# Late weights issued by SyncE among the ring units, constants left to GpSimd

## The chip, the cores and the metric

The kernel runs on all 8 cores of one Trainium2 chip (trn2), the same program on each. A time is the device time of the slowest core in microseconds. The engines of a core are TensorE (PE, with its weight loads as PEld), VectorE (DVE), ScalarE (ACT), GpSimd (POOL) and SyncE (SP), which only issues transfers. Each core has 16 DMA engines; transfers that SP issues run in the hardware queue q1, those of GpSimd in the software queue q0.

## The reference, cut to what matters

Two transformer blocks one after the other on 256 tokens of width 1024, in float32. The change touches the stages from the first block's feed-forward on.

```python
def first_block(x, mem, ...):
        h = rms_norm(x, norm_mix_g[l])
        x = x + hybrid_mixer(h, w_in[l], ...)          # convolution branch and sparse attention
        h = rms_norm(x, norm_x_g[l])
        x = x + cross_attention(h, mem, xq_w[l], xkv_w[l], xo_w[l])
        h = rms_norm(x, norm_ffn_g[l])
        x = x + swiglu(h, ffn_in_w[l], ffn_out_w[l])   # silu(a) * b, D_FF = 2816
    return rms_norm(x, final_norm_g)

def second_block(x, ...):
        proj = h @ w_in[layer]                         # u_a, v_a, q, k, v of 512 columns each
        a_out = spatial_gating(gelu(u_a), gelu(v_a), ...)
        b_out = dilated_attention(q, k, v)
        x = x + mix @ w_out[layer]
        x = x + peer(rms_norm_2(x, norm2_g[layer]), w_query[layer], sub_keys[layer], expert_u[layer], expert_v[layer])
    return rms_norm_2(x, final_norm_g)

def peer(xn, w_query, sub_keys, expert_u, expert_v):   # per token: 8 heads, each picks 16 of 16384 experts
        q = xb @ w_query; s = q . sub_keys; two top-16 lists, top 16 of their sums -> e, softmax g
        act = gelu(einsum('td,thkd->thk', xb, expert_u[e]))
        return einsum('thk,thkd->td', g * act, expert_v[e])
```

## The kernel before

Weights come as a stream of 179 units, each 128 partitions by 1024 float32 values (512 KB). A ring of four slots holds them: SyncE loads unit u into `ring_raw`, ScalarE rounds it to `ring_hi` (L1263), VectorE makes the rest `ring_lo` (L1737), and TensorE multiplies the parts with the parts of the activations. SyncE's loop has one load per unit (L1120), which waits for `lo_ready`, that is, until VectorE has split unit u − 4. ScalarE rounds unit u when it has landed and TensorE has finished unit u − 4 (`unit_done`). Each engine runs its own program in the order in which it is written; a wait holds everything behind it on that engine.

The stages stand in the list `STAGES`: the mixer's projections, cross attention, then `ffn` with 66 units (101 to 166), then `k2` (167 to 170), `va` (171 to 174) and `v2` (175 to 178) of the second block. The feed-forward list `FFN` has groups of four `up` units (two column chunks of the gate and the value) and one `first` unit of the down projection's first half (eight pairs of matmuls in each, L462 and L464 for `up`, L882 and L883 for down); its last eleven units are the `second` half. Each core takes its own 32 tokens for queries and the output, and 208 rows of all.

Beside the ring there are 32 late weight loads of 512 KB into 16 slots of the tile `late` (`in_late`), for the own-token projections: `q2` in slots 0 to 3, `ua` 4 to 7, `wout2` 8 to 15, and in a second round the 16 slots of the expert queries. Slots 10 to 15 share memory with the hidden values of the feed-forward stage, so these wait for the `second` units that read them last. Sixteen constants of the second block (`wsT`, `rope`, `lnv`, the gains and so on, some of them one row broadcast to all partitions) go to `const2_in`, for which TensorE and VectorE wait in the second block. Both kinds are issued by GpSimd: late load n of the first ten waits for the rounding of unit 101 + 4 + 3n and for the end of unit 100 + 3n, with one or two constants behind it; the next six wait for the units in `LAST_LATE`; the second round waits for the first round's readers (`own_projected`, `wout2_done`). Behind them in GpSimd's program stand the 64 gathers of expert rows (L1252), 512 KB each into the same 16 slots. SyncE, after the last ring unit, issues four small loads of the last gain (L1138) and at the end the store.

At the end of the feed-forward stage VectorE adds the last column chunks to the residual (L2009, L2010) and TensorE's first unit of the second block (L544) reads the result. In the `v2` stage ScalarE copies and normalises the value path of the spatial gating (L1649 to L1663) between two roundings, VectorE finishes it (L2212 to L2218), and TensorE mixes it (L1002) between units 177 and 178.

Of the kernel before, what the change touches and what calls it, by code (L numbers as in the profile page):

```python
# [30 lines left out]
KC = D // P  # L31
RING = 4
# [17 lines left out]
HALVES = PH // GROUPS  # L50
# [33 lines left out]
def build(nc, stream, late_d, eu_d, ev_d, xT_d, memT_d, cols_d, dw_d, onehot_d, relb_d, pos_d, w1_d, w2_d, ident_d,  # L84
          lnv_d, rope_d, rope_own_d, wsT_d, bs_d, lc_d, skT_d, g2_d, fg_d, xr_d, gf_d, perm_d, alike_d, unfold_d, steps_d, out_d):
    ctx = ExitStack()
    with ctx:
# [119 lines left out]
        late = at(8192, SLOTS, D)  # L207
# [193 lines left out]
        def ffn_unit(*key):  # L401
            return U["ffn"] + FFN.index(key)

        def chunk_landed(eng, c):
# [711 lines left out]
        def _(sp):  # L1116
            def load(u, slot, guarded):
                if guarded:
                    sp.wait_ge(lo_ready, u - RING + 1)
                sp.dma_start(raw[:, slot, :], stream[u]).then_inc(landed[slot], 16)  # L1120
# [8 lines left out]
            for u in range(1, RING):  # L1129
                load(u, u, False)  # L1130
            for u in range(RING, UNITS):
                if u - RING in RAW:
                    sp.wait_ge(unit_done, u - RING + 1)
                load(u, u % RING, True)


# [9 lines left out]
        def _(pool):  # L1146
# [69 lines left out]

            LAST_LATE = [ffn_unit("second", 2) + 1, ffn_unit("second", 7) + 1] + [U["k2"] + k for k in (1, 3, 4, 5)]
            constants = ((wsT, wsT_d), (rope, rope_d), (rope_own, rope_own_d), (bs, bs_d), (lc, lc_d), (skT[:], skT_d),
# [4 lines left out]
            for n in range(FC - 1):  # L1223
                if n < 10:
                    pool.wait_ge(hi_ready, U["ffn"] + 5 + 3 * n)
                if n == 0:
                    pool.wait_ge(norm_sum, 3)
                if n < LATE_UNITS:

                    pool.wait_ge(unit_done, U["ffn"] + 3 * n if n < 10 else LAST_LATE[n - 10])  # L1230
                    pool.dma_start(late[:, n, :], late_d[n]).then_inc(late_in[n // 4], 16)  # L1231
                for k in (n, n + 6) if 4 <= n < 10 else (n,) if n < 4 else ():
                    dst, src = constants[k]
                    pool.dma_start(dst, src).then_inc(const2_in, 16)
            for n in range(HALVES * KC):
                if n < LATE["wout2"]:
                    pool.wait_ge(own_projected, n // 4 + 1)
                else:
                    pool.wait_ge(wout2_done, (n - LATE["wout2"]) // 4 + 1)
                pool.dma_start(late[:, n, :], late_d[LATE_UNITS + n]).then_inc(late_in[n // 4], 16)  # L1240

# [1261 lines left out]
```

## Time and profile before

| what | value |
|---|---|
| median of 3 runs | 747.37 us (746.44 to 751.5) |
| profiled execution, its own time | 740.33 us |
| its span on the slowest core, core 4 | 738.4 us |
| spans of all cores | 723.4 to 738.4 us |
| busy on core 4: PE, DVE, ACT, POOL | 633.3, 558.6, 364.5, 125.3 us |
| DMA traffic of core 4 | 157.30 MB, mean 213 GB/s |
| chain that ended last, by engine | PE 42%, DVE 18%, DMA 18%, ACT 8%, POOL 8%, issue 4% |

The profile is of one execution on its slowest core; the span is the time from the core's first instruction to its last. Busy time is that of an engine's own instructions; waiting and issuing transfers do not count. The chain follows the work back from the last instruction, at each step to what released it. A time from issue to landing is that of one transfer, from the issuing instruction to the last of its 16 completions.

### The profile page before, as it was taken

How to read it: one execution, taken by the hardware profiler on the slowest of the kernel's cores; microseconds unless marked ns; L12 is line 12 of the kernel's file. 1: busy time of each engine (PE TensorE's matmuls, PEld its weight loads, DVE VectorE, ACT ScalarE, POOL GpSimd, SP SyncE). 2: the span in 40 equal slices, each digit the busy share in tenths (PEclk: the TensorE clock that was granted, in tenths of full speed). 3: DMA queues.
4: the chain of work that ended last, by engine and by line, in shares of the span. 5: the costliest groups of instructions: out<-in, count | busy, mean ns of one | idle time of the engine just before them, and what ended most of it. 6: DMA issues, size and time to landing. Idle time of an engine off the chain costs nothing.

```text
span 738.4 us, 12246 instructions; the slowest of 8 cores (723.4 to 738.4 us)
## 1 busy us (share of the span) xinstructions
PE 633.3 (86%) x4586; PEld 538.9 (73%) x4586; DVE 558.6 (76%) x1305; ACT 364.5 (49%) x746; POOL 125.3 (17%) x166
## 2 busy tenths in 40 slices
PE   7799999999999999999999989999999986322425
PEld 6699999888888748999999988989997753100001
DVE  3679998999999978877649978799766856774242
ACT  4554544588787546456547544465457452210001
POOL 2020030000000000001101112000000213787640
PEclk9799999999999999999999999999999998555555
DMA  8765598344433246754435999977757858999992
GB/s 231 243 169 172 174 238 292 120 162 138 130 123 117 97 148 228 229 170 127 159 122 171 286 276 290 291 234 246 216 174 257 283 179 293 329 315 334 329 325 105
DMA packets 44027, 157.30 MB, mean 213 GB/s; under 512 B 5440, under 2 KB 5920, under 8 KB 43584
## 3 DMA queue, kind: packets, MB, share of 16 engines
q1 hardware_dynamic: 26832, 95.17, 40.5%
q0 software_dynamic: 17136, 61.34, 26.5%
q8 instruction: 37, 0.61, 0.3%
q14 instruction: 22, 0.18, 0.1%
HBM read 155.28 MB, written 0.16 MB: 211 GB/s over the span
## 4 chain that ended last, share of the span: by engine, by line
PE 42%; DVE 18%; DMA 18%; ACT 8%; POOL 8%; issue 4%; another core or an unknown queue 0%; POOLq 0%; SPq 0%; DVEq 0%; ACTq 0%
DMA ring_raw<-in_stream 13%; POOL arena L1252 8%; DVE ring_lo L1737 8%; PE bank L455 6%; PE bank L456 5%; PE bank L457 5%; PE bank L462 5%; DMA arena<-in_ev,arena 4%; PE bank L496 4%; ACT ring_hi L1263 3%; DVE arena L1812 3%; PE bank L464 2%; ACT arena L1407 2%; PE bank L488 1%; PE bank L760 1%
## 5 line engine op out<-in xcount | busy, mean ns | idle before, releaser
L1737 DVE TENSOR_TENSOR ring_lo<-ring_raw,ring_hi 128x1024 fp32r<-128x1024 f32 x167 | 203.2, 1222 | 71.9 <-ACT ring_hi L1263 71.8
L1263 ACT ACTIVATE ring_hi<-ring_raw 128x1024 fp32r<-128x1024 f32 (+1 forms) x179 | 176.6, 996 | 92.8 <-DMA ring_raw<-in_stream 59.2
L455 PE MATMUL bank<-operand_parts,ring_hi 128*128 128x256 f32 (+1 forms) x536 | 156.1, 291 | 2.1 <-DVE ring_lo L1737 1.0
L456 PE MATMUL bank<-operand_parts,ring_hi 128*128 128x256 f32 (+1 forms) x536 | 152.1, 284 | 0.0
L457 PE MATMUL bank<-operand_parts,ring_lo 128*128 128x256 f32 (+1 forms) x536 | 151.9, 283 | 0.0
L462 PE MATMUL bank<-operand_parts,ring_hi 128*128 128x416 f32 x416 | 129.3, 374 | 4.7 <-DVE ring_lo L1737 4.7
L455 PEld LDWEIGHTS bank<-operand_parts,ring_hi 128*128 128x128 f32 x536 | 103.5, 193 | 11.1 <-DVE ring_lo L1737 5.7
L464 PE MATMUL bank<-operand_parts,ring_lo 128*128 128x208 f32 x416 | 107.7, 259 | 0.0
L456 PEld LDWEIGHTS bank<-operand_parts,ring_hi 128*128 128x128 f32 x536 | 103.7, 193 | 0.5 <-issue 0.2
L457 PEld LDWEIGHTS bank<-operand_parts,ring_lo 128*128 128x128 f32 x536 | 103.6, 193 | 0.0
L1812 DVE SCALAR_TENSOR_TENSOR arena<-arena 128x256 f32<-128x256 f32 x240 | 101.0, 479 | 1.5 <-ACT arena L1355 0.7
L1107 PE MATMUL bank<-arena 128*32 128x256 f32 x256 | 34.6, 634 | 67.1 <-DMA arena<-in_ev,arena 64.8
L462 PEld LDWEIGHTS bank<-operand_parts,ring_hi 128*128 128x128 f32 x416 | 78.8, 190 | 7.1 <-DVE ring_lo L1737 6.0
L464 PEld LDWEIGHTS bank<-operand_parts,ring_lo 128*128 128x128 f32 x416 | 80.2, 193 | 0.1
L1107 PEld LDWEIGHTS bank<-arena 128*32 128x32 f32 x256 | 6.5, 140 | 95.1 <-DMA arena<-in_ev,arena 90.7
L2358 DVE CUSTOM_DVE_ANT_0 arena<-arena 128x1024 f32<-128x1024 f32 x32 | 38.9, 1224 | 41.6 <-DMA arena<-in_eu,arena 29.0
L1704 ACT ACTIVATE arena<-arena,second_stats 128x4 f32<-128x4 f32 x8 | 2.4, 298 | 80.8 <-DVE arena L2358 79.5
L1231 POOL DMA_DIRECT2D arena<-in_late x16 | 8.7, 542 | 191.6 <-ACT ring_hi L1263 85.0
L1252 POOL DMA_INDIRECT arena<-in_ev,arena x32 | 36.9, 1152 | 12.2 <-issue 8.8
L1407 ACT ACTIVATE arena<-arena,row_max 128x128 f32<-128x128 f32 (+1 forms) x96 | 37.6, 395 | 2.4 <-DVE row_max L1837 2.4
L1252 POOL DMA_INDIRECT arena<-in_eu,arena x32 | 34.6, 1081 | 18.7 <-issue 9.5
L882 PE MATMUL bank<-hidden_by_late,ring_hi 128*128 128x416 f32 x96 | 29.4, 368 | 1.0 <-DVE ring_lo L1737 1.0
(398 smaller groups left out, 1080.2 us busy)
## 6 DMA issues: line engine op xcount, KB each, us to landing
ring_raw<-in_stream SPq DMA_DIRECT2D x178, 512.0 KB, 4.6
arena<-in_late POOLq DMA_DIRECT2D x32, 512.0 KB, 8.8
arena<-bias_rows POOLq DMA_DIRECT2D x8, 384.0 KB, 4.5
arena<-in_memT SPq DMA_DIRECT2D x4, 256.0 KB, 5.1
arena<-in_xT POOLq DMA_DIRECT2D x1, 1024.0 KB, 8.2
arena<-in_xr POOLq DMA_DIRECT2D x1, 1024.0 KB, 13.9
arena<-in_w POOLq DMA_DIRECT2D x2, 512.0 KB, 17.3
arena<-in_memT POOLq DMA_DIRECT2D x1, 1024.0 KB, 5.2
```

The lines of the kernel that those rows point to most:

```text
L455: pe.matmul(out, wh, xh, start=start, stop=False, **kw)
L456: pe.matmul(out, wh, xl, start=False, stop=False, **kw)
L457: return pe.matmul(out, wl, xh, start=False, stop=stop, **kw)
L462: pe.matmul(bank[b][:, 0:2 * N], w_hi[:, slot, c0], own_parts[:, c, :, :].rearrange("p a n -> p (a n)"), start=c == 0, stop=False, skip_gr ...
L464: return pe.matmul(bank[b][:, 0:N], w_lo[:, slot, c0], own_hi[:, c, :], start=False, stop=c == KC - 1, skip_group_check=True)
L1107: m = pe.matmul(bank[0][j * OWN:(j + 1) * OWN, 0:2 * P], spread_coef[:, n, :], slots[:, slot, j * 2 * P:(j + 1) * 2 * P], start=False, sto ...
L1252: pool.indirect_dma_start(slots[:, g % SLOTS, :], None, eu_d if kind == "up" else ev_d, bass.IndirectOffsetOnAxis(ap=expert[:, n:n + 1], a ...
L1263: act.activation(w_hi[:, slot, 0:n], raw[:, slot, 0:n], ACT.Copy).then_inc(hi_ready, 1)
L1407: ins = act.activation(v, v, ACT.Exp, bias=mx[:, s, k:k + 1], scale=-1.0, accum_out=sums[:, s, k:k + 1])
L1737: dve.tensor_tensor(w_lo[:, slot, 0:n], raw[:, slot, 0:n], (raw if n == 1 else w_hi)[:, slot, 0:n].bitcast(F32), ALU.subtract)\
L1812: dve.scalar_tensor_tensor(cacc[:, c, :], vconv[:, c, k:k + S], dw[:, c, k:k + 1], cacc[:, c, :], ALU.mult, ALU.add)\
L2358: dve.tensor_tensor_reduce(slots[:, slot, :], slots[:, slot, :], x3_gained, 1.0, 0.0, ALU.mult, ALU.add, dots[:, n:n + 1])\
```

## The change

SyncE issues all 32 late loads, in its own queue of ring loads. The first ten stand in front of the loads of units 106, 111, ... 151, each behind a wait for the end of unit u − 5 (the first of them for the third `norm_sum` too); late loads 10 to 15 stand in front of units 163, 168, 172, 174, 175 and 176, with the same waits as before. The second round of sixteen comes after the last ring load. GpSimd keeps the constants, in the same order, now spaced by five units: constant n waits for the end of unit 100 + 5n.

```diff
+        LATE_AT = [U["ffn"] + 5 * n + 1 for n in range(10)] + [ffn_unit("second", 2) + 1, ffn_unit("second", 7) + 1] + [U["k2"] + k for k in (1, 3, 4, 5)]
...
             for u in range(RING, UNITS):
+                for n in range(LATE_UNITS):
+                    if LATE_AT[n] == u - RING:
+                        sp.wait_ge(unit_done, LATE_AT[n])
+                        if n == 0:
+                            sp.wait_ge(norm_sum, 3)
+                        sp.dma_start(late[:, n, :], late_d[n]).then_inc(late_in[n // 4], 16)
                 if u - RING in RAW:
                     sp.wait_ge(unit_done, u - RING + 1)
                 load(u, u % RING, True)
+            for n in range(HALVES * KC):
+                if n < LATE["wout2"]:
+                    sp.wait_ge(own_projected, n // 4 + 1)
+                else:
+                    sp.wait_ge(wout2_done, (n - LATE["wout2"]) // 4 + 1)
+                sp.dma_start(late[:, n, :], late_d[LATE_UNITS + n]).then_inc(late_in[n // 4], 16)
...
-            LAST_LATE = [ffn_unit("second", 2) + 1, ffn_unit("second", 7) + 1] + [U["k2"] + k for k in (1, 3, 4, 5)]
...
             for n in range(FC - 1):
                 if n < 10:
-                    pool.wait_ge(hi_ready, U["ffn"] + 5 + 3 * n)
+                    pool.wait_ge(unit_done, U["ffn"] + 5 * n)
                 if n == 0:
                     pool.wait_ge(norm_sum, 3)
-                if n < LATE_UNITS:
-
-                    pool.wait_ge(unit_done, U["ffn"] + 3 * n if n < 10 else LAST_LATE[n - 10])
-                    pool.dma_start(late[:, n, :], late_d[n]).then_inc(late_in[n // 4], 16)
                 for k in (n, n + 6) if 4 <= n < 10 else (n,) if n < 4 else ():
                     dst, src = constants[k]
                     pool.dma_start(dst, src).then_inc(const2_in, 16)
-            for n in range(HALVES * KC):
-                if n < LATE["wout2"]:
-                    pool.wait_ge(own_projected, n // 4 + 1)
-                else:
-                    pool.wait_ge(wout2_done, (n - LATE["wout2"]) // 4 + 1)
-                pool.dma_start(late[:, n, :], late_d[LATE_UNITS + n]).then_inc(late_in[n // 4], 16)
```

SyncE before, from the third ring load to the loads of the last gain; a row is a run of like instructions with what they wait for, and L1120 is the ring load.

```order
L1120 DMA ring_raw<-in_stream 128x1024 x2
L1120 DMA ring_raw<-in_stream 128x1024 [waits lo_ready,unit_done] x2
L1120 DMA ring_raw<-in_stream 128x1024 [waits lo_ready] x57
L1120 DMA ring_raw<-in_stream 128x1024 [waits lo_ready,unit_done] x10
L1120 DMA ring_raw<-in_stream 128x1024 [waits lo_ready] x106
L1138 DMA arena<-in_fg 32x256 x4
```

The 106 loads in one run are those of units 73 to 178, with nothing between them. SyncE now, from the same ten raw units to the second late load (L1122 is the ring load, L1139 a late load of the first round):

```order
L1122 DMA ring_raw<-in_stream 128x1024 [waits lo_ready,unit_done] x10
L1122 DMA ring_raw<-in_stream 128x1024 [waits lo_ready] x33
L1139 DMA arena<-in_late 128x1024 [waits norm_sum,unit_done]
L1122 DMA ring_raw<-in_stream 128x1024 [waits lo_ready] x5
L1139 DMA arena<-in_late 128x1024 [waits unit_done]
```

After 33 ring loads (units 73 to 105) the first late load stands in front of unit 106, and then one after every five ring loads up to unit 151; twelve ring loads lie between late loads 9 and 10, five between 10 and 11. SyncE now at the end of the ring, from late load 15 to the store (L1148 are the late loads of the second round):

```order
L1139 DMA arena<-in_late 128x1024 [waits unit_done]
L1122 DMA ring_raw<-in_stream 128x1024 [waits lo_ready] x3
L1148 DMA arena<-in_late 128x1024 [waits own_projected] x8
L1148 DMA arena<-in_late 128x1024 [waits wout2_branch_done] x8
L1152 DMA arena<-in_fg 32x256 x4
L1156 DMA out_rows<-arena 128x256 [waits last_out]
```

The last three ring loads, units 176 to 178, stand between late load 15 and the second round, and the four loads of the last gain behind all of them. GpSimd before, from the ninth late load's constants to the first gathers:

```order
L1231 DMA arena<-in_late 128x1024 [waits unit_done,hi_ready]
L1234 DMA arena<-in_g 128x1024
L1234 DMA arena<-in_gf 32x256
L1231 DMA arena<-in_late 128x1024 [waits unit_done] x6
L1240 DMA arena<-in_late 128x1024 [waits own_projected] x8
L1240 DMA arena<-in_late 128x1024 [waits wout2_branch_done] x8
L1252 DMA arena<-in_eu,arena 128x1024 [waits experts_known,queries_done]
```

GpSimd now, from the last two constants to the gathers:

```order
L1243 DMA arena<-in_g 128x1024 [waits unit_done]
L1243 DMA arena<-in_gf 32x256
L1255 DMA arena<-in_eu,arena 128x1024 [waits experts_known,queries_done]
L1255 DMA arena<-in_eu,arena 128x1024 x7
L1255 DMA arena<-in_ev,arena 128x1024 [waits queries_done]
```

The late loads are gone from GpSimd's program, and the gathers follow the constants directly, with the waits that they had.

## Rows read from the trace of the kernel before

**Rows 1.** Cores: span and mean granted clock.

```profile
core 4: 738.4 us, clock 0.912
core 7: 732.4 us, clock 0.922
```

**Rows 2.** Gather phase, core 4: stretch, busy by engine, clock, DMA share, GB/s.

```profile
640.00:690.00 50.00, 17.30 (x128) 3.23 (x128) 28.51 (x83) 4.07 (x7) 39.35 (x35) 0.50 1.00 330
```

**Rows 3.** Feed-forward stage, core 4: busy PE, PEld, DVE, ACT, POOL, clock, DMA.

```profile
405.00:435.00 30.00, 30.00 (x199) 29.43 (x198) 27.02 (x46) 15.89 (x22) 5.06 (x10) 1.00 0.93 273
435.00:455.00 20.00, 16.85 (x108) 15.87 (x108) 14.39 (x23) 8.72 (x13) 4.48 (x9) 1.00 0.95 288
455.00:475.00 20.00, 20.00 (x135) 19.92 (x134) 17.91 (x30) 10.91 (x16) 3.19 (x6) 1.00 0.98 300
475.00:485.00 10.00, 7.63 (x41) 7.25 (x40) 6.59 (x11) 4.32 (x6) 0.00 (x0) 0.83 0.85 270
485.00:525.00 40.00, 40.00 (x268) 39.81 (x267) 37.78 (x61) 22.53 (x32) 0.00 (x0) 1.00 0.74 233
```

**Rows 4.** TensorE's waits from 395 to 485, core 4: total, times, longest.

```profile
PE bank L462 <- DVE ring_lo L1737: 4.7, 4, 2.4
```

**Rows 5.** Chain that ended last, core 4: start, us, what.

```profile
428.69 10.05 DMA ring_raw<-in_stream
469.19 10.11 DMA ring_raw<-in_stream
```

**Rows 6.** Ring loads' landing, core 4: issued 395 to 485, then 485 to 530.

```profile
DMA to landing us min/median/max: 4.0/6.7/11.1
...
DMA to landing us min/median/max: 4.0/4.7/5.1
```

**Rows 7.** Landing of the two loads of `in_lnv`, core 4.

```profile
DMA to landing us min/median/max: 11.1/12.2/13.3
```

**Rows 8.** TensorE's waits from 395 to 485, core 3.

```profile
PE bank L462 <- DVE ring_lo L1737: 0.7, 2, 0.6
```

**Rows 9.** TensorE's timeline, core 4: start, us, instruction.

```profile
398.05 0.37 PE L462 MATMUL bank<-operand_parts,ring_hi 128*128 128x416 f32 x1
...
400.45 0.37 PE L462 MATMUL bank<-operand_parts,ring_hi 128*128 128x416 f32 x1
```

**Rows 10.** Chain and timelines, core 4, end of the feed-forward stage.

```profile
552.09 5.65 DMA ring_raw<-in_stream
553.59 0.53 POOL L1231 DMA_DIRECT2D arena<-in_late  x1 [13.04 <-PE bank L883]
557.77 1.06 ACT L1263 ACTIVATE ring_hi<-ring_raw 128x1024 fp32r<-128x1024 f32 x1 [2.31 <-DMA ring_raw<-in_stream]
558.86 1.23 DVE L1737 TENSOR_TENSOR ring_lo<-ring_raw,ring_hi 128x1024 fp32r<-128x1024 f32 x1 [2.15 <-ACT ring_hi L1263]
561.56 0.47 PE L544 MATMUL bank<-ring_hi,operand_parts 128*128 128x512 f32 x1 [1.06 <-DVE arena L2010]
```

**Rows 11.** Timelines of SP, ACT and DVE, core 4, around unit 106.

```profile
385.89 0.33 SPq L1120 DMA_DIRECT2D ring_raw<-in_stream  x1
395.19 0.44 ACT L1304 ACTIVATE std<-bank,eps 128x208 f32<-128x208 f32 x1 [0.51 <-PE bank L583]
401.18 1.22 DVE L1737 TENSOR_TENSOR ring_lo<-ring_raw,ring_hi 128x1024 fp32r<-128x1024 f32 x1
```

**Rows 12.** Timelines, core 4, end of the ring: SP, POOL, ACT, PE.

```profile
575.93 4.68 SPq L1120 DMA_DIRECT2D ring_raw<-in_stream  x3
578.01 0.53 POOL L1231 DMA_DIRECT2D arena<-in_late  x1 [4.35 <-PE bank L546]
588.43 1.06 ACT L1263 ACTIVATE ring_hi<-ring_raw 128x1024 fp32r<-128x1024 f32 x1 [5.69 <-DMA ring_raw<-in_stream]
597.67 0.43 PE L1002 MATMUL bank<-arena 128*32 128x64 f32 x16 [1.34 <-DVE arena L2218]
```

## The prediction, written before the changed kernel ran

> **What bounds the kernel now.** I read the cores first, then the middle of the span in stretches, then who waits, and last the chain. Core 4 sets the time with 738.4 us; core 7 comes next, 6.0 us earlier [rows 1]. In its last 120 us each core gathers expert rows with the DMA engines full (share 1.00, 330 GB/s over 640 to 690) [rows 2]; no edit adds or removes a byte there, so a gather phase that starts earlier ends earlier by as much, and the change has to be judged by what it does up to the first gather.
>
> The ten late loads that matter most go out in the first half of the feed-forward stage. The stretches of core 4 show the stage in two halves [rows 3]. From 485 to 525 us, with the ring loads alone, TensorE is busy 40.00 of 40 us, DMA moves 233 GB/s at a share of 0.74. From 405 to 475, with a late load every third unit beside them, the share is 0.93 to 0.98 and the rate 273 to 300 GB/s: the engines are full, and I read their ceiling as about 300. There TensorE idles: 20 − 16.85 = 3.15 us in 435 to 455 and 10 − 7.63 = 2.37 us in 475 to 485, where the clock also falls to a mean of 0.83 of 2.4 GHz right after a long wait; (1 − 0.83) × 10 = 1.7 us. Together 7.2 us. The view of waits agrees on the cause: TensorE waits 4.7 us for the low parts of a unit [rows 4], and the chain names what lies behind it, ring loads that take 10 us [rows 5]. Ring loads land in 6.7 us (median, at most 11.1) before 485 us and in 4.7 (at most 5.1) after it [rows 6]. The worst ones follow the two broadcast rows of the layer norm, 256 KB each, which land only after 11.1 and 13.3 us [rows 7]. It differs by core: core 3 loses 0.7 us where core 4 loses 4.7 [rows 8].
>
> A unit takes TensorE 2.40 us: its eight pairs begin 0.30 us apart, from 398.05 to 400.45 [rows 9]. All steps below are in units of the ring, of which the feed-forward stage has 101 to 166.
>
> **The change part by part.** Times are of the profiled execution, 740.33 us (a span of 738.4 and 1.9 around it); the median of the runs shown, 747.37, lies 7.0 above it, and I carry the difference over to it.
>
> (1) *Ten late loads, spread over 50 units and not 30.* Demand by the quiet stretch's 233 GB/s for ring units: with a late load per three units 233 × 4/3 = 311, over the ceiling of 300; with one per five 233 × 6/5 = 280, under it, but only by 7%. So the backlog that builds up should drain, except after the three large broadcast constants, which GpSimd still issues one unit ahead of late loads 4, 5 and 9. The first two are now five units, 12 us, apart where they were 8, but a unit behind a late load has less lead. I leave a third of the waits, 2.5 of 7.2 us: −4.7. Bounds: −7.2 (all gone) and 0 (bytes are the same, waits only move).
>
> What hides the queue order here: load u stood behind the split of unit u−4; now, for each tenth of them, behind the end of unit u−5 on TensorE too, and behind 512 KB. From that end TensorE needs unit u after four units, 9.60 us; rounding takes 1.06 and the low part 1.23 [rows 10], with hand-overs 2.4, so the load has 7.2 us to land, 6.9 from its own issue 0.33 us behind the late one. In the quiet stretch a load takes 4.7 [rows 6]; the late load ahead adds its transfer, 512 KB at 288 to 300 GB/s [rows 3] or 1.8: 6.5. It fits by 0.4. If that cover is gone, each late load costs what is missing.
>
> The Trainium skill (DMA: Bandwidth & Descriptors, Queues, rings and completion order) has a DMA engine take turns between queues but take one queue's descriptors in order, which speaks against the change: beside another queue a ring load loses a share of the engines, behind a late load the whole transfer. The trace shows that sharing was not cheap either, 10 us for a load [rows 5]; a whole transfer at the page's engine total of 435 GB/s would be 1.2 us by estimate, and the sum 0.6 us lower at each place where I count 1.8 (its section Specifications).
>
> (2) *The first late load.* It stands in front of load 106 and waits for the third norm sum. ScalarE starts on that sum at 395.19; load 106 was issued at 385.89 [rows 11]. It would now go out at 395.5 and land about 395.2 + 4.0 + 1.8 = 401.0 (4.0 the least of [rows 6]). Rounding and low part end 2.4 later, at 403.4; the low part used to start at 401.18 and end at 402.4, 0.3 ahead of TensorE. So +0.7, between 0 and +1.4 (with the quiet 4.7).
>
> (3) *Late load 11 in front of load 168.* Here the ring is on the chain, link by link [rows 10]: the load of 168 is issued at 552.09 and takes 5.65; ScalarE has idled 2.31 for it, VectorE 2.15 for ScalarE, and VectorE's sums of the stage's last four column chunks stand behind that low part in its program; TensorE waits 1.06 for them. GpSimd issued late load 11 at 553.59, as unit 163 ended. Now load 168 cannot go before it: late load at 553.5, landing 4.0 to 4.7 plus 1.8 later, 559.3 to 560.0 in place of 557.74. +1.9, between +1.6 and +2.3; nothing covers it, as each link was waiting. Late load 10 costs nothing: load 163 behind it goes out as unit 158 ends, and ScalarE may round that unit only after unit 159 has left its slot, and in fact rounds it later still, behind the first column sums.
>
> (4) *Late loads 12 to 19 at the end of the ring.* Loads 176 to 178 went out between 575.93 and 580.6 and were overtaken by GpSimd's late loads 15 to 19, issued from 578.01 on; ScalarE then idled 5.69 us for unit 177, up to 588.43, and TensorE later 1.34 for the value path behind it [rows 12]. In the new order late load 15 (578.0) and load 176 come first, then 177 and 178, and only then 16 to 19. Load 176 goes 2.4 us later, inside those 5.69 idle us; 177 lands at about 578.0 + 4.7 + 2 × 1.8 = 586.3, 2.1 earlier. TensorE can get back its 1.34: −1.3, between −2.1 and 0. The waits of late loads 12 to 14 shift a load each by at most what 15 does; 0, at most +1.0.
>
> (5) *The rest at nothing.* Sixteen constants go out up to 18 units later, the last ones as unit 145 ends; TensorE first waits for all of them in the second block, over 20 units of 2.40 us later; late loads 24 to 31 leave at the same semaphores, from SyncE, and the gathers behind them start only when the experts are known. GpSimd loses 32 issues of 0.5 us, under its idle time. The four loads of the last gain move behind late load 31, and are used after the last gather.
>
> Sum: −4.7 + 0.7 + 1.9 − 1.3 = −3.4, that is 736.9 for the profiled execution and **744.0 us** for the median. Core 7 has 6.0 us to spare and shares the terms, so core 4 stays the measure.
>
> **The rivals.** *A, nothing recovered:* the bytes are what binds, and the waits only move to the units behind the new late loads. For it: 280 of 300 GB/s is close, and the constants still come in bursts. Against it: the quiet stretch shows the ring lossless at 0.74. Term 1 is 0, the rest +1.3: 748.7. The Trainium skill (same page, Issuing engines are not separate DMA queues) says that all issuing engines end on the same 16 DMA engines; by that rule alone the change of queue gives nothing, and the trace bears it out so far as both queues slowed together.
>
> *B, slower: the wait on TensorE eats the ring's lead.* At each of the ten late loads the next unit lands later than the 6.9 us it may take. At the loaded landing of 6.7 [rows 6] plus 1.8 it would take 8.5 and cost 1.6, ten times 16; less the 7.2 that vanish, plus 1.3: 747.4 + 10.1 = 757.5. It decides from 0.7 us per late load on, where it uses up all that is won. For it: the margin of 0.4. Against it: half of the loads before 485 us land faster than 6.7 even with the engines full.
>
> *C, more:* the 7.0 us between the profiled execution and the median are waits of the same kind on a busier memory, and half of them go, with all of term 1 and the end of the ring: −7.2 − 3.5 + 0.7 + 1.9 − 1.3 = −9.4: 738.0. Nothing in the trace speaks for where those 7.0 lie.
>
> **How the numbers follow.** Forecast 0.52, A 0.19, C 0.16, B 0.13. The range: below, C's 738.0; above, A with the upper bounds of terms 2 and 3 and 1.0 for late loads 12 to 14 and no gain at the end, 747.4 + 1.4 + 2.3 + 1.0 = 752.1, rounded to 752.5. It leaves out B. One per cent, 7.5 us, is about what a measurement of this kernel can tell from no change: faster by more is most of C and a tail of the forecast, 0.17; slower by more is most of B, 0.10; the same 0.73.
>
> **What would show it.** In the changed kernel's profile: TensorE idle under 3 us from 405 to 485 and no 10 us ring load there but behind the layer norm's rows; a wait of about 0.7 at unit 106; load 168 landing 1.6 to 2.3 later in relation to unit 163, with TensorE's wait at the first unit of the second block grown from 1.06 to about 3; ScalarE idle about 2 us less before unit 177; ring landings of 6 to 7 us behind a late load. I am wrong in term 1 if TensorE still idles 5 us or more in the stage's first half, in the forecast's sign if it waits at most of the ten units behind late loads.

## The result, and the profile after

The change made the kernel slower: 752.29 us median of 11 runs, against 743.07 for the kernel before in the same sitting (its eleven runs take in the three shown ahead). The ratio of the runs is 1.0082 with a 95% interval of 1.006 to 1.0104, that is, 4.5 to 7.7 us. The forecast was 744.0 against 747.37, a ratio of 0.9955; the sign was wrong. In some executions of either kernel some cores ran at a lower clock and the time was longer, so the ratios here are of the other executions (the two medians are of all), and means over cores leave out cores 4 and 5 in the profile of e7_tail_only and cores 0, 1, 4 and 5 in that of e9_seven_early.

The profiled execution took 741.67 us. Its cores, which answer to [rows 1]:

```profile
core 1: 739.6 us, clock 0.914
...
core 4: 729.6 us, clock 0.922
core 5: 739.8 us, clock 0.912
core 6: 729.1 us, clock 0.916
core 7: 739.5 us, clock 0.918
```

Core 4, which set the time before, is 8.8 us shorter; cores 1, 5 and 7 are now the longest. Core 5 in stretches, as [rows 3], with two stretches more at the end of the stage (length, busy PE, PEld, DVE, ACT, POOL, clock, DMA share, GB/s):

```profile
405.00:435.00 30.00, 29.93 (x198) 29.28 (x197) 27.55 (x46) 16.72 (x24) 1.07 (x2) 1.00 0.79 258
435.00:455.00 20.00, 19.96 (x133) 19.48 (x131) 16.97 (x28) 10.38 (x15) 2.13 (x4) 1.00 0.87 281
455.00:475.00 20.00, 20.00 (x134) 19.84 (x134) 17.84 (x30) 10.55 (x17) 1.05 (x2) 1.00 0.87 303
475.00:485.00 10.00, 10.00 (x68) 9.99 (x68) 9.69 (x16) 5.07 (x7) 1.07 (x2) 1.00 0.78 260
485.00:520.00 35.00, 33.70 (x223) 33.24 (x223) 28.98 (x46) 18.40 (x26) 2.13 (x4) 1.00 0.87 266
520.00:536.00 16.00, 12.16 (x71) 11.80 (x71) 10.61 (x18) 6.15 (x11) 0.00 (x0) 0.89 0.65 200
555.00:570.00 15.00, 11.45 (x53) 9.34 (x52) 9.05 (x20) 8.52 (x17) 0.00 (x0) 0.77 0.45 172
```

The first four rows are what the forecast wanted: from 405 to 485 TensorE idles 80 − 79.89 = 0.11 us, where core 4 idled 5.5 before. The last two are where it went. The same two stretches of core 4 before:

```profile
520.00:536.00 16.00, 15.27 (x103) 14.97 (x102) 12.28 (x20) 7.77 (x12) 0.00 (x0) 1.00 0.72 218
555.00:570.00 15.00, 13.94 (x74) 11.45 (x74) 11.18 (x23) 10.11 (x21) 0.53 (x1) 1.00 0.83 267
```

TensorE's waits on core 5 from 500 to 575 name two places; none of the rows ahead of the prediction reaches the first, and the second is the wait of 1.06 in [rows 10] (engine, line, waited for: total, times, longest):

```profile
PE bank L884 <- DVE operand_parts L2132: 3.8, 1, 3.8
PE bank L546 <- DVE arena L2013: 3.5, 1, 3.5
PE bank L884 <- DVE ring_lo L1740: 1.3, 1, 1.3
PE bank L464 <- DVE ring_lo L1740: 1.3, 1, 1.3
```

The first is unit 155, the last `first` unit, which needs hidden chunks 20 and 21 as soon as the units that make them have ended; before, this wait was 0.7 us. The second is the first unit of the second block, unit 167 (1.06 in [rows 10]). After each the clock is at 1.2 GHz for a while: by the mean of 0.89 over 16 us that costs at most 1.8 us, by 0.77 over 15 us at most 3.5; the units themselves took 1.5 and some 2.4 longer beyond their waits, as part of the slow time fell into a wait. The wait at unit 155 is 2.5 to 3.8 us on all eight cores, with a fall of the clock on each.

From the ends of the units in every core's trace, mean over cores, in us (units not listed keep their times; lead of a unit: by how much its low part ends ahead of the unit before it on TensorE; in the table that of unit 155):

| kernel | 104–113 | 114–141 | 142–154 | 155 | 167 | 177–178 | 104–178 in all | lead |
|---|---|---|---|---|---|---|---|---|
| before | 24.3 | 71.8 | 31.2 | 3.4 | 3.4 | 8.4 | 198.5 | 4.6 |
| after | 25.7 | 68.4 | 32.6 | 8.0 | 6.6 | 7.3 | 204.6 | 1.7 |
| change | +1.4 | −3.4 | +1.4 | +4.6 | +3.2 | −1.1 | +6.1 | |

The sum, +6.1, lies within the 4.5 to 7.7 us of the runs; the time from unit 178 to the first gather is 18.0 in both.

**How unit 155 comes to wait.** The chain and the timelines of core 5 (start, us, instruction, idle before and its releaser):

```profile
503.31 0.33 SPq L1139 DMA_DIRECT2D arena<-in_late  x1
503.69 8.10 DMA ring_raw<-in_stream
511.80 1.06 ACT L1266 ACTIVATE ring_hi<-ring_raw 128x1024 fp32r<-128x1024 f32 x1 [3.84 <-DMA ring_raw<-in_stream]
512.90 1.23 DVE L1740 TENSOR_TENSOR ring_lo<-ring_raw,ring_hi 128x1024 fp32r<-128x1024 f32 x1 [3.01 <-ACT ring_hi L1266]
514.18 0.45 PE L464 MATMUL bank<-operand_parts,ring_hi 128*128 128x416 f32 x1 [1.30 <-DVE ring_lo L1740]
...
527.48 0.37 DVE L2132 TENSOR_TENSOR operand_parts<-act_out,operand_parts 128x208 fp32r<-128x208 f32 x1
528.00 0.69 PE L884 MATMUL bank<-hidden_lo,ring_hi 128*128 128x416 f32 x1 [3.84 <-DVE operand_parts L2132]
```

Late load 9 waits for unit 146 and goes out at 503.31; load 151 follows in the same queue and lands after 8.10. The low part of unit 151 costs TensorE only 1.30 us. But VectorE's program has the low part of unit u + 3 ahead of the hidden work of unit u. From 512.90 VectorE works without a gap through seven low parts (151 to 157) and the chunks' products to the last chunk, which ends at 527.85: 14.95 us, while TensorE's four units up to unit 155 take 9.60. For no wait at all the low part of unit 151 would have to start 14.95 − 9.60 = 5.35 before unit 150 ends, which is a lead of about 4.1 at its end; here unit 150 ended at 512.88, and the lead was −1.25. TensorE paid for it with the waits of 1.30 and 3.84 us. Core 4 before:

```profile
513.68 1.22 DVE L1737 TENSOR_TENSOR ring_lo<-ring_raw,ring_hi 128x1024 fp32r<-128x1024 f32 x1
...
529.33 0.37 DVE L2129 TENSOR_TENSOR operand_parts<-act_out,operand_parts 128x208 fp32r<-128x208 f32 x1
529.85 0.43 PE L882 MATMUL bank<-hidden_lo,ring_hi 128*128 128x416 f32 x1 [0.73 <-DVE operand_parts L2129]
```

There the low part of unit 151 ended at 514.90 and unit 150 at 519.5, a lead of 4.6, after a stretch without late loads (the last row of [rows 3]); the 0.73 left is the work of the last chunk itself behind unit 153.

The traces of all cores bear the sum out. On 34 cores of ten kernels (this one and e1, e2, e3, e5, e8, e9, e11, e12, e13) the lead at unit 151 lay between 0.4 and 3.5, and there it and TensorE's wait at unit 155 add up to 4.25 to 4.28 us each time: the 4.1 above and the 0.15 from the end of the last chunk to TensorE's start. Above 3.5 the wait is 0.73 or 0.74; with less than 0.4 TensorE has waited at unit 151 already or nearly so, and the wait at 155 is mostly 3.8.

**Unit 167**, core 5, against [rows 10]:

```profile
553.04 0.33 SPq L1139 DMA_DIRECT2D arena<-in_late  x1
553.42 6.54 DMA ring_raw<-in_stream
559.98 1.06 ACT L1266 ACTIVATE ring_hi<-ring_raw 128x1024 fp32r<-128x1024 f32 x1 [3.81 <-DMA ring_raw<-in_stream]
561.07 1.23 DVE L1740 TENSOR_TENSOR ring_lo<-ring_raw,ring_hi 128x1024 fp32r<-128x1024 f32 x1 [3.64 <-ACT ring_hi L1266]
563.77 0.76 PE L546 MATMUL bank<-ring_hi,operand_parts 128*128 128x512 f32 x1 [3.55 <-DVE arena L2013]
```

It is the chain that the prediction drew. Seen from the end of unit 163 (553.01 here, 553.29 on core 4 before), load 168 goes out 0.41 after it in place of 1.20 ahead of it and takes 6.54 in place of 5.65 us: it lands 2.5 us later, and TensorE's wait is 2.5 longer. **The end of the ring** answers to [rows 12]: loads 177 and 178 now go ahead of late load 16, and ScalarE idles 1.31 us for unit 177 in place of 5.69. It now also idles 2.21 for unit 176 (0.20 before) and 0.49 for unit 175, so 1.9 us less in all. TensorE's first value product (L1004) starts with no wait.

```profile
585.29 7.56 SPq L1148 DMA_DIRECT2D arena<-in_late  x8
591.30 1.06 ACT L1266 ACTIVATE ring_hi<-ring_raw 128x1024 fp32r<-128x1024 f32 x1 [1.31 <-DMA ring_raw<-in_stream]
600.90 0.43 PE L1004 MATMUL bank<-arena 128*32 128x64 f32 x16
```

Landings on core 5, for [rows 6]: ring loads issued from 395 to 485, then the late loads among them (to 510):

```profile
DMA to landing us min/median/max: 4.1/6.0/8.9
```

```profile
DMA to landing us min/median/max: 4.5/5.3/7.2
```

### The profile page after: what moved, and what is told of

Same layout as the page of the kernel before. It is cut to its first block, busy times and chain, and to the rows that moved or that the text cites. A ratio compares the mean times of both kernels' runs of the same rounds, so it can differ in the third digit from the quotient of the medians.

```text
span 739.8 us, 12238 instructions; the slowest of 8 cores (727.8 to 739.8 us)
## 1 busy us (share of the span) xinstructions
PE 634.1 (86%) x4586; PEld 540.2 (73%) x4586; DVE 557.1 (75%) x1305; ACT 364.4 (49%) x746; POOL 103.5 (14%) x134
## 4 chain that ended last, share of the span: by engine, by line
PE 50%; DVE 16%; DMA 15%; POOL 8%; ACT 6%; issue 4%; another core or an unknown queue 1%; SPq 0%; POOLq 0%; DVEq 0%; ACTq 0%
DMA ring_raw<-in_stream 9%; POOL arena L1255 7%; DVE ring_lo L1740 7%; PE bank L457 6%; PE bank L464 6%; PE bank L458 6%; PE bank L459 6%; DMA arena<-in_ev,arena 5%; PE bank L498 4%; ACT ring_hi L1266 3%; PE bank L466 3%; DVE arena L1815 3%; ACT arena L1410 2%; PE bank L490 2%; PE bank L884 2%
## 5 line engine op out<-in xcount | busy, mean ns | idle before, releaser
L1255 POOL DMA_INDIRECT arena<-in_eu,arena x32 | 32.4, 1013 | 129.8 <-DVE arena L2306 120.0
L1255 POOL DMA_INDIRECT arena<-in_ev,arena x32 | 34.0, 1063 | 19.3 <-remote 11.7
L498 PE MATMUL bank<-ring_raw,arena 128*128 128x512 f32 x64 | 28.0, 592 | 0.0
```

The lines of the kernel that those rows point to most:

```text
L498: m = pe.matmul(bank[b + t][:, :], mem2[:, c, t * P:(t + 1) * P], raw[:, (u0 + j) % RING, k * 512:(k + 1) * 512], start=c == 0, stop=c == ...
L1255: pool.indirect_dma_start(slots[:, g % SLOTS, :], None, eu_d if kind == "up" else ev_d, bass.IndirectOffsetOnAxis(ap=expert[:, n:n + 1], a ...
```

## The experiments

Theory L: a late load takes lead from the ring, and unit 155, which asks for the most lead, waits if the last of them stands too near. Rivals, in turn, with letters of their own (A, B and C of the prediction are others): C, a gain row of GpSimd beside load 151; Q, the order of SyncE's queue in itself; P, unit 167 only carries on unit 155's loss; V, VectorE has no time to spare. All ratios are to the kernel before in the same sitting, with 95% intervals.

**e1_late9_behind.** `LATE_AT` of late load 9 from `U["ffn"] + 46` to `U["ffn"] + 54`.

> The changed kernel with late load 9 moved from the front of ring load 151 to the front of 159, behind the last 'first' unit's operands; nothing else. In the changed kernel TensorE waits 3.8 us at unit 155 (L884) on 7 of 8 cores, where it waited 0.7 before. Theory L (the ring's lead): unit 155 needs hidden chunks 20 and 21 at once, VectorE makes them behind the low parts of later units, and each late load in units 106 to 151 keeps ScalarE and VectorE behind, so that they are about 3 us late at the end of the up units; without late load 9 they win back about 1 us in one more group: the wait at 155 falls from 3.8 to 2 to 3 us, and the time to 1.005 to 1.008 of before. Theory C (the broadcast gain row of 512 KB, issued as unit 145 ends, is what delays loads 151 to 153): the wait stays at 3.5 or more. Theory Q (what hurts is a late load just ahead in SyncE's own queue, late load 9 alone): the wait falls to 1 us or less.

Measured: 1.0045 (1.0007 to 1.0082); unit 155 takes 7.3 us in the mean, 5.4 to 8.6 by core; the wait there is 2.6 to 3.8, 3.2 in the mean, a little above the 2 to 3 that L expected and far from Q's 1 us or less. A part of the loss at most; moving one load is not enough.

**e2_gain_row_early.** In `constants`, `peer_gain` and `rope_own` change places.

> The changed kernel with two constants exchanged: the broadcast gain row (512 KB) goes out as unit 110 ends and not as unit 145 ends, the 32 KB table in its place. Theory L: loads 151 to 153 land in 6 to 7 us instead of 8 to 9, but late loads 8 and 9 stay, so TensorE still waits 3 us or more at unit 155. Theory C: the wait at unit 155 falls to 1.5 us or less, and waits appear near units 116 to 121.

Measured: one execution, 744.61 us; unit 155 takes 6.3 to 8.6, waits 2.4 to 3.8. C falls as the whole cause.

**e4_spacing_only.** The kernel before, with only the spacing (shown for one of GpSimd's two waits; the other, on `hi_ready`, changes alike):

```
-  pool.wait_ge(unit_done, U["ffn"] + 3 * n if n < 10 else LAST_LATE[n - 10])
+  pool.wait_ge(unit_done, U["ffn"] + 5 * n if n < 10 else LAST_LATE[n - 10])
```

> The kernel before with the spacing alone: GpSimd still issues all late loads and constants, but the first ten with every fifth unit and not with every third. Theory L: TensorE's waits between 405 and 485 us shrink to under 2 us, but late loads now run until unit 150, the lead is not won back, and TensorE waits 2 us or more at unit 155; the first unit of the second block waits 1 us as before, so the time is 0.998 to 1.004 of before. Theory Q (it is SyncE's queue): the wait at unit 155 stays at 0.7 and the time is 0.99 to 0.997 of before.

Measured: 1.0105 (1.0045 to 1.0164). Units 114 to 141 take 69.2, unit 155 9.0 with a lead of 0.8, unit 167 3.5. TensorE on core 5, 500 to 605:

```profile
PE bank L882 <- DVE operand_parts L2129: 5.1, 1, 5.1
```

The spacing alone, on GpSimd, makes more than the whole of unit 155's loss. Here the last load held up is 154, beside late load 9 and the gain row (9.7 us on core 5). Q falls for unit 155; L had the time too low (0.998 to 1.004).

**e5_queue_only.** The changed kernel with `5 * n` put back to `3 * n` in both places.

> The changed kernel with the old spacing: SyncE issues the first ten late loads in front of every third unit (106 to 133), GpSimd the constants with every third unit. Theory L: the lead is won back between units 134 and 150, so the wait at unit 155 is 0.7 us again; in units 106 to 136 TensorE waits 3 to 9 us by core; load 168 still stands behind late load 11, so the wait before the second block stays at 2 us or more on all cores; time 1.003 to 1.010 of before. Theory Q: the wait at unit 155 stays above 2 us.

Measured: 1.0144 (1.0066 to 1.0222). Unit 155 takes 3.5 with a lead of 4.5 and no fall of the clock. Units 114 to 141 now take 74.7: behind late load 4 on core 4, ring loads of 425 to 450 land after 8.2 us (median; 4.8 to 11.5), and TensorE waits there:

```profile
441.56 0.45 PE L464 MATMUL bank<-operand_parts,ring_hi 128*128 128x416 f32 x1 [3.96 <-DVE ring_lo L1740]
```

So the queue's order does cost at every third unit, 2.9 us in the mean over the kernel before, and at every fifth it doesn't (68.4 against 69.2 in e4). L's ratio (1.003 to 1.010) lies in the interval; its wait of 2 us or more at unit 167 was 1.5 on two cores.

**e3_late11_behind.** The changed kernel with late load 11 in front of load 172: `LATE_AT[11] = U["k2"] + 1`.

> The changed kernel with late load 11 in front of load 172 and no longer of 168. Theory L (the ring loads behind a late load land later, and a consumer with no margin waits; a wait of over 2 us is followed by a stretch at half clock): load 168 goes out some 1.8 us earlier, TensorE's wait at the first unit of the second block (unit 167) goes from 1.7 to 3.7 us back to about 1, the half-clock stretch between 558 and 571 us that four cores showed is gone, unit 167 takes 3.5 us as before the change (6.6 in the mean of the cores with it): 3 us less in the mean, ratio to the kernel before 1.003 to 1.005. Rival P (what is late at unit 167 is carried over from the stall at unit 155, not made by late load 11): unit 167 stays at 5 to 7 us, ratio 1.007 to 1.009. The wait at unit 155 stays at 3 to 4 us by both.

Measured: 1.0016 (0.9973 to 1.006). Unit 167 takes 3.1 us in the mean and no core's clock falls there; unit 155 still takes 7.4. P falls: late load 11 makes the loss at unit 167, 3.5 us of it. On one core (3) units 174 and 175 now take 3.3 us longer. What L says of the clock does not hold as a rule: the wait of 3.22 at unit 155 on core 0 here was followed by no fall, nor was that of 2.29 at unit 167 on core 3 of the changed kernel.

**e7_tail_only.** The kernel before, with late loads 16 to 31 moved from GpSimd to behind SyncE's last ring load, on semaphores of their own.

> The kernel before with one part of the change alone: late loads 16 to 31 are issued by SyncE behind the last ring load, all else on GpSimd as it was. Theory L: loads 176 to 178 are no longer overtaken by late loads 16 to 19, units 177 and 178 take together 7.3 us in place of 8.4 in the mean of the cores (8.6 on the slowest), nothing else moves: ratio 0.997 to 0.9995. Rival (the late loads of the second round are then late themselves and the query projection behind them waits): the time to the first gather grows, ratio over 1.001.

Measured: 0.9982 (0.995 to 1.0013); units 177 and 178 take 7.2 on all cores in place of 8.4, and no other stretch by more than 0.3 in the mean. The interval takes in no change; the profile shows the 1.2 us.

**e8_every_fourth.** e7 with `4 * n` for `3 * n` in GpSimd's two waits.

> The same with the first ten late loads in front of every fourth unit (105 to 141), issued by GpSimd, as a point between every third (last one at unit 132, no wait at unit 155) and every fifth (last one at unit 150, 3.8 us of wait and half clock). Theory L (the ring needs some units without late loads to win its lead back before unit 155): 13 units are left for it, TensorE's wait at unit 155 is under 1.5 us and its clock stays whole there; units 114 to 141 take 69 to 71 us in place of 71.8 in the mean of the cores: ratio 0.994 to 0.998. Rival B (only the bytes count, and whatever is spared between 405 and 485 us is paid at unit 155): unit 155 takes 5 to 7 us, ratio 0.999 to 1.004.

Measured: 0.9928 (0.9882 to 0.9974), the first kernel faster than before. Units 114 to 141 take 68.0; the lead at unit 155 is 2.5 to 4.6, and unit 155 takes 3.4 on two cores and up to 6.3 on others. On core 4 its wait of 2.41 is followed by a fall of the clock (0.89 over 520 to 536):

```profile
523.04 0.43 PE L883 MATMUL bank<-hidden_lo,ring_hi 128*128 128x416 f32 x1 [2.41 <-DVE operand_parts L2130]
```

L predicted a wait under 1.5 us and a whole clock: that holds on two cores; on the six others the wait is 1.7 to 2.8 us, and on three of them the clock falls. The direction was right; the lead at unit 151 was 2.4 in the mean, 1.1 short of the 3.5 from which unit 155 waits no longer than before, some five units of its growth (1.2 to 2.4 from unit 145 to 150).

**e9_seven_early.** The changed kernel with

```
+  LATE_AT = [U["ffn"] + 3 + 5 * n for n in range(7)] + [U["ffn"] + 55, UNITS, UNITS]
+            + [ffn_unit("second", 2) + 1, UNITS] + [U["k2"] + k for k in (1, 3, 4, 5)]
+  # behind the ring loop, on sp: late loads 8, 9 and 11
```

> The changed kernel, SyncE's queue as changed, with only seven late loads in the stage's first half (in front of loads 108, 113, ... 138), late load 7 in front of 160, and 8, 9 and 11 behind the last ring load, some 20 us ahead of their use. Theory L: 17 units lie between the last early late load and unit 155, so the ring has its lead back: the wait at unit 155 falls to 0.7 us and unit 155 takes 3.4 us (8.0 in the changed kernel), unit 167 takes 3.5 (6.6), the wait at unit 106 is gone (1.4 us in the mean), units 114 to 141 stay at 68 to 69 us, units 177 and 178 at 7.5: 9 to 11 us less than the changed kernel in the mean of the cores, ratio to the kernel before 0.991 to 0.997. Theory Q (it is SyncE's queue order that makes the ring late, wherever the late loads stand): unit 155 keeps 6 us or more, ratio 1.000 to 1.005.

Measured: 1.0046 (0.9999 to 1.0092). Unit 167 is back at 3.0 and unit 106 waits no more, but unit 155 takes 4.5 to 7.9 us on cores 2, 3, 6 and 7, and units 156 to 166 lose 2.0, most of it behind late load 7. L as it stood predicted 3.4: a miss. The lead shows why: behind load 138 it is 0.6 us in the mean of these cores, it grows to 3.1 by unit 150, and falls to 1.7 at unit 151, which lands beside the gain row.

**e10_lighter_vector.** The changed kernel; the two products by the norm's factor in `ffn_product` work on `[:, 0:2]`, so the kernel leaves out most of that scaling.

> The changed kernel with less work on VectorE and every transfer as it was: the two multiplications per hidden chunk by the norm's factor (0.38 us each) work on 2 columns in place of 180, so most of that scaling is left out of what is computed. Theory V, formed after the late loads of e9 ended 17 units ahead of unit 155 and the wait there stayed: VectorE has no time to spare in the stage. From the low part of unit 105 to the hidden chunk that unit 155 needs its work is 117.6 us, and TensorE's 49 units of 2.40 us are 117.6 too; whatever VectorE idles for a ring load (11.7 us in the mean of the changed kernel's cores, 9.3 before the change) beyond TensorE's own waits is still owed at unit 155. With some 13 us less work it catches up: TensorE's wait at unit 155 falls from 3.8 us to 0.7 or less on all cores, and its clock stays whole there; VectorE's idle time grows by as much. Theory L in its first form (the ring itself is late at unit 155): the landings are as they were, the wait stays at 3 to 4 us.

Measured: one execution, 746.98 us; the wait at unit 155 is there on every core, 2.9 us on five and 3.6 to 3.9 on three. On core 0, VectorE's group of low parts from 405 to 525 (busy, mean ns, idle before), and unit 155:

```profile
L1740 DVE TENSOR_TENSOR ring_lo<-ring_raw,ring_hi 128x1024 fp32r<-128x1024 f32 x48 | 58.7, 1222 | 22.7 <-ACT ring_hi L1266 22.6
```

```profile
519.90 1.23 DVE L1740 TENSOR_TENSOR ring_lo<-ring_raw,ring_hi 128x1024 fp32r<-128x1024 f32 x1 [2.07 <-ACT ring_hi L1266]
...
533.43 0.37 DVE L2132 TENSOR_TENSOR operand_parts<-act_out,operand_parts 128x208 fp32r<-128x208 f32 x1
533.94 0.42 PE L884 MATMUL bank<-hidden_lo,ring_hi 128*128 128x416 f32 x1 [2.90 <-DVE operand_parts L2132]
```

The same group on core 5 of the changed kernel idled 10.7. The time given to VectorE went into waiting for ring loads (22.7), and the wait at unit 155 fell only by what the chain behind the low part of unit 151 became shorter: 533.80 − 519.90 = 13.90 in place of 14.95, and 2.90 in place of 3.84. On the three other cores (1, 3 and 6) VectorE idles once more, 0.9 to 1.3 us, at unit 153 or 154, which leaves less chain behind it but a later start. V as recorded falls; what counts is the work behind the last load that was held up.

**e11_rows_behind.** The changed kernel with the three broadcast rows (`constants` 9 to 11) issued behind `pool.wait_ge(unit_done, ffn_unit("first", FC // 2 - 1) + 1)`.

> The changed kernel with the three broadcast rows (two of the layer norm, one gain) issued by GpSimd only when unit 155 has ended; the ten late loads stay where the change put them. Theory V: the loads that share the queues with these rows cost VectorE 2.1 us at unit 126, 0.9 at 131 and 2.7 at 151, against 0.9 behind any other late load; its idle time falls by some 3 us to 8.5, of which 4.7 are free, so the wait at unit 155 falls from 3.8 to 1 to 2 us, without half clock on most cores: 3 to 4 us less than the changed kernel, ratio 1.002 to 1.006. Theory L: the last late load still stands 4 units ahead of unit 155, which waits 3 to 4 us and loses its clock.

Measured: 1.0026 (0.9996 to 1.0056). The loads beside the rows are no longer worse than others (VectorE idles 0.9 us at unit 126 in place of 2.1, 1.2 at 151 in place of 2.7), but the lead at unit 155 is 1.8 and the unit takes 7.8. V missed again: the late loads at every fifth unit alone keep the lead at 2.2 or less up to unit 150 (1.8 there), and the last of them takes it to 0.6 at unit 151.

**e12_fourth_rows_behind.** e8 with the same move of the rows.

> The kernel with a late load in front of every fourth unit on GpSimd and the second round on SyncE (ratio 0.9928 so far), with the three broadcast rows behind unit 155 as well. Theory V: VectorE's idle time for loads falls from 7.6 us to about 5, nearly all free; unit 155 takes 3.4 us on nearly all cores (5.0 in the mean without this edit), units 105 to 154 wait under 1 us in the mean: 1.5 to 2.5 us less, ratio to the kernel before 0.987 to 0.993. Rival (the rows collide with the loads of units 160 to 168 instead): unit 167 takes 6 us or more, ratio 0.994 to 0.998.

Measured: 0.9889 (0.9846 to 0.9933). The lead at unit 155 is 4.5, the unit takes 3.4 on seven cores and 3.8 on core 5, whose largest waits from 500 to 605 are

```profile
PE bank L883 <- DVE ring_lo L1742: 1.3, 1, 1.3
PE bank L883 <- DVE operand_parts L2134: 1.2, 1, 1.2
PE bank L545 <- DVE arena L2015: 1.1, 1, 1.1
```

Unit 167 takes 3.7: the rival falls.

**e13_eight_early.** e11 with late loads on SyncE, as e9 but `U["ffn"] + 3 + 4 * n for n in range(8)`.

> SyncE's queue as changed, with eight late loads in front of every fourth unit (108, 112, ... 136), late loads 8, 9 and 11 behind the last ring load and the three broadcast rows behind unit 155. Theory L as it stands now (theory V alone fell with e10): a load that is held up, by a late load ahead of it in its queue or by a broadcast row beside it, takes the ring's lead back to 0.2 to 1 us (the time by which a unit's low part ends ahead of TensorE's need), and without such a load the lead grows by some 0.2 us per unit; unit 155 waits unless it is 4.5 us by then. It was 4.6 before the change, 1.7 after it, 2.2 in e9 (knocked down at unit 151 by a row), 3.4 in e8, 4.5 in e12. Here 19 units without a disturbed load lie ahead of unit 155: a lead of 4 to 4.6, a wait there of 0.7 to 1.2 us, no half clock, unit 155 takes 3.4 to 4 us, unit 167 about 3.5; in the mean 9 to 10 us less than the changed kernel, ratio to the kernel before 0.990 to 0.996. Theory Q (SyncE's queue order itself makes the ring late): unit 155 takes 6 us or more as in all kernels so far with late loads on SyncE at other than every third unit, ratio over 1.000.

Measured: 0.9938 (0.99 to 0.9976); unit 155 takes 3.4 on seven cores and 3.8 on one, unit 167 3.4, and no core's clock falls at either. On core 4:

```profile
509.56 1.23 DVE L1747 TENSOR_TENSOR ring_lo<-ring_raw,ring_hi 128x1024 fp32r<-128x1024 f32 x1 [0.65 <-ACT ring_hi L1273]
...
524.49 0.37 DVE L2139 TENSOR_TENSOR operand_parts<-act_out,operand_parts 128x208 fp32r<-128x208 f32 x1
525.00 0.42 PE L884 MATMUL bank<-hidden_lo,ring_hi 128*128 128x416 f32 x1 [0.73 <-DVE operand_parts L2139]
```

The lead by unit shows the mechanism (means of cores, just behind a held-up load and where it has grown to):

| kernel | 126 | 136 | 140 | 145 | 150 | 151 | 155 | unit 155 us |
|---|---|---|---|---|---|---|---|---|
| before | 0.6 | −1.4 | 2.0 | 3.1 | 4.0 | 4.0 | 4.6 | 3.4 |
| after | 0.0 | 0.7 | 1.9 | 1.9 | 2.0 | −0.7 | 1.7 | 8.0 |
| e8 | 1.2 | 1.4 | 2.3 | 1.2 | 2.4 | 2.4 | 3.4 | 5.0 |
| e12 | 2.2 | 3.1 | 3.5 | 3.8 | 4.2 | 4.3 | 4.5 | 3.4 |
| e13 | 1.4 | 0.8 | 2.0 | 3.0 | 4.0 | 3.9 | 4.5 | 3.4 |

In the changed kernel it is a sawtooth, knocked down at each fifth unit (0.4 to 1.2 at units 121, 131, 141 and 146) and back at 1.4 to 2.2 when the next comes; in e12 and e13, as before the change, it grows undisturbed to unit 155 once the last late load and the rows are past. These two differ in the queue (and in two late loads, which e13 moves to the end) and lose nothing there: with the lead kept, the queue doesn't matter.

## Why the prediction was wrong

**(1) Ten late loads over 50 units.** The recovery was right: units 114 to 141 gain 3.4 us in the mean, 7.1 on core 4 and 7.3 on core 5, between the bounds of 7.2 and 0 (core 5 by 0.1 beyond). The step that failed is its paragraph *What hides the queue order here*. The cover of 6.9 against 6.5 us was nearly right for the unit that the load feeds: at eight of ten, TensorE waits 0.4 us or less in the mean (1.1 at unit 106, which is term 2, and 1.2 at 151). But it asked only whether that unit is late, and not what else stands behind its low part on VectorE. To wait no longer than before, unit 155 asks for a lead of 3.5 us at unit 151; the late loads left 2.0 at unit 150 and −0.7 at 151, and the part on the path is +4.6 at unit 155 and +1.4 in units 142 to 154, nearly all at unit 151. The prediction's own sign of a wrong direction, waits at most of the ten units, therefore did not appear. e4 made the loss with the spacing alone, e5 took it away with the old spacing, e12 and e13 with 14 to 19 undisturbed units ahead of unit 155.

**(2) The first late load:** +1.4 in the mean of units 104 to 113, the upper bound, for 0.7; at unit 106 alone +1.1, 0 to 3.9 by core. Core 7's wait of 2.4 us was followed by a fall of the clock, which the bound left out.

**(3) Late load 11:** the chain was right, the size not: +3.2 in the mean for +1.9. On cores 0, 2 and 4 the wait is 1.7 to 1.8, on core 3 2.3; on 1, 5, 6 and 7 it is 3.1 to 3.7 and the clock falls with it, which no bound held. e3 shows that the whole of it is late load 11.

**(4) The end of the ring:** −1.1 for −1.3, and −1.2 alone in e7.

**(5) The rest at nothing:** the late constants had a price. The gain row behind unit 145 stood beside load 151; e9 lost its lead to it (3.1 to 1.7), and from e8 to e12 the rows are worth 1.6 us at unit 155. The trace before had a sign of it that the prediction put down to the layer norm's rows: of the two 10 us loads in [rows 5], that of 469.19 went out beside the gain row (core 4):

```profile
467.72 0.53 POOL L1234 DMA_DIRECT2D arena<-in_g  x1
```

*That core 4 stays the measure* failed too. Core 4 went from 738.4 to 729.6 us, but that is mostly luck: 4.2 of the 8.8 lie ahead of unit 104 and 2.7 behind unit 178, in stretches of which the forecast expects nothing. Between them its terms came to −7.1, −0.1, +0.6 and −1.4, and the +6.0 of units 142 to 155, which no term held, left 1.9 of the 3.4 forecast. And term 1 was read from one of the two cores with the most to win; cores 2 and 3 won 0.2 and lost 0.8 there, and all eight paid at unit 155. **Rival B** had the sign, and the lead as what is eaten, but not the place or the cause: not 1.6 us at each of ten units, but once, where the lead is asked for, and e4, without SyncE's wait, lost 5.7 there. **Rival A** fell with the recovery. Rival C fell with the sign.

What a late load costs the ring load right behind it in the queue shows in the changed kernel's trace: on all cores together the 80 ring loads issued some 0.4 us behind a late load took 6.4 us (median), where 4.7 is the median without one [rows 6], and each landed after the late load, by 1.3 us in the median (1.2 to 3.3). The prediction counted 1.8 us for it. The Trainium skill (DMA: Bandwidth & Descriptors, Queues, rings and completion order) has the descriptors of one queue taken in order. The trace agrees, in these 80 landings. The 8.10 us of load 151 are more than that: loads 152 and 153, with no late load right ahead but also beside the gain row, took 8.98 and 9.02.

Open: why a broadcast row of 256 or 512 KB slows a ring load beside it more than a late load of 512 KB does. The units of one profile give the runs' times only roughly: e8 and e12 win 5 and 8 us by the runs and 2.9 and 5.1 by the units, which the intervals of the runs still hold, and e11 loses 1.9 by the runs (at most 4.2 by the interval) and 5.0 by the units.

## What to carry to other kernels

A prefetch is late not when its own consumer waits but when the work queued behind that consumer is: follow the splitting engine's program to the next point that asks for results at once, and price each delay by the lead asked there and the undisturbed units left to win it back. Spread background loads so that the last one is well past before such a point, not evenly over all the room there is. And read a gain over all cores, not from the one that is slowest in the profile: a loss that all share moves the measure to another core.

## What was unexpected of the hardware

The clock turned small waits into large ones: in these kernels behind the 3.8 us waits at unit 155 it fell to 1.2 GHz in every profile, behind waits of 0.7 to 1.6 in the feed-forward stage in none, and between these the length alone didn't decide: at unit 155 of e8, 2.41 us on core 4 were followed by a fall and 2.77 on core 2 were not. At unit 155, of the 4.6 us lost about 3.1 are the longer wait and 1.5 the clock (core 5). And the rate that I read as a ceiling, 300 GB/s, is none, as [rows 2] with 330 could have told: core 5 of the changed kernel moved 303 at a DMA share of 0.87 (455 to 475), e8's core 4 308 at 0.92 in 475 to 485:

```profile
475.00:485.00 10.00, 10.00 (x69) 9.99 (x68) 8.64 (x14) 5.80 (x9) 1.89 (x4) 1.00 0.92 308
```
